# The rows of the first expert round made by float32 products with masks, in place of an indirect fetch

## The chip, the cores and the metric

The kernel runs on one core of a Trainium2 chip, in float32. The metric is the time of one execution on the device in microseconds. Its inputs are 512 tokens of width 1024 and the weights of one layer, among them those of 32 experts (three matrices of 1024 x 512 floats each, 201 MB in all), which are read once each from the memory outside the core.

## The reference

One layer: a gated merge of a spatial-gating branch and a sliding-window attention, and after it a mixture of experts. Only the second half matters here.

```python
hn = rmsnorm(h, norm_ffn_g[l])
glog = (xf @ w_rg + b_rg)                      # 4 groups, the best one is taken
elog = ...                                     # 8 experts in it, the best two are taken
combine = ...                                  # (512 tokens, 32 experts), two weights per token
for e in range(N_EXPERTS):
    h = silu(xf @ w_gate[e]) * (xf @ w_up[e])
    y = y + combine[:, e:e + 1] * (h @ w_down[e])
return rmsnorm(x + y, norm_final_g)
```

## The kernel before

The first 425 us compute the merge and the normed tokens `hn`. The router's logits follow, and VectorE makes from them the two experts and the two row numbers of every token. Then come rounds. A round takes two experts (in some rounds four), packs up to 64 of an expert's tokens into 64 columns of `packT`, and does on TensorE: the gate product (`project`, 8 blocks of 128 channels for each of two experts), the transposes of the weights (`turn_weights`), the up product (`project` again), the transposes of the activated rows (`turn_rows`), and the down product (`project_down`). The products of round i-1 are spread to the tokens (`spread`) inside round i.

The tokens of the first three rounds reach `packT` in this way: VectorE compares a row of numbers with the row numbers of the tokens and writes `masks` (`mask_rows`); TensorE multiplies these with the token numbers and so gets a token for each row (`number_rows`, one column); VectorE copies it as an integer to `row_token`; GpSimd fetches the 128 rows of 1024 floats from `hn_rows`, a copy of `hn` outside the core (`fetch_rows`); TensorE transposes them, four channel blocks for the left half and four for the right (`turn_fetched`); ScalarE copies the left half to `packT` (`copy_turned`, signal `pack_a`), VectorE the right half (`copy_right`, `pack_b`). Between the router and the first round TensorE runs products of no use (`fill`).

The order on each engine is the order in which the code is written. Nothing is planned by a table. The queue that matters beside the engines is SyncE's: it issues all loads of weights, one after the other, and waits ahead of a load until the buffer is free. From the first round on, the pieces of the buffers of round 0 come free by blocks of the gate and the up product (`gate_half_done`, `up_half_done`), by halves of the down product (`down_half_done`), and SyncE issues 256 to 1024 KB after each. The gate of expert 0 lies in four places: `gate_head`, `gate_third`, `gate_fourth` and `first_gate`; the semaphore `slot_loaded0` counts them together, and the first gate product waits for all of them. `R[6]` is the first half of the gate weights of round 1, and `first_down[1]` a part of the down weights of round 0.

Of the kernel before, what the change touches and what calls it, by code (L numbers as in the profile page):

```python
# [8 lines left out]
F32 = mybir.dt.float32  # L9
F32R = mybir.dt.float32r  # L10
BF16 = mybir.dt.bfloat16
# [6 lines left out]
P = 128  # L18
# [7 lines left out]
def build_block(nc, x, norm_mix_g, w_in, gate_bias, gmlp_ln_g, gmlp_ln_b, gmlp_w_s, gmlp_b_s,  # L26
# [118 lines left out]
    sort_cmp = at("sort_cmp", [P, SORTED, SORTED], F32, 192)  # L145
    order_cmp = at("order_cmp", [1, SORTED, SORTED], F32, 192)
# [57 lines left out]
    masks = at("masks", [P, 2, TT, 2 * P], F16, 192)  # L204
# [6 lines left out]
    with ctx:  # L211
# [165 lines left out]
        FIRST_LOADED = (96, 32, 32, 64)  # L377
# [42 lines left out]
        def _(sp):  # L420
# [189 lines left out]
        def _(pool):  # L610
# [40 lines left out]
            def fetch_rows(r):  # L651
                if r:
                    pool.wait_ge(left_turned, r)
                    pool.wait_ge(right_turned, r)
                pool.wait_ge(row_token_ready, r + 1)
# [5 lines left out]
            for r in range(3):  # L661
                fetch_rows(r)
# [3 lines left out]
        def _(pe):  # L666
# [276 lines left out]
            def number_rows(r, b):  # L943

                cols = slice(r % 2 * P, (r % 2 + 1) * P)
                for t in range(TT):
                    for k in range(2):
                        pe.wait_ge(masks_ready, 2 * TT * r + 2 * t + k + 1)
                        mm = pe.matmul(bank[b][:, 0:1], masks[:, k, t, cols], token_number[:, t:t + 1],
# [3 lines left out]
            def turn_fetched(r, n, b):  # L953

                pe.wait_ge(rows_landed, 16 * (r + 1))
# [32 lines left out]
            def project(line, slots, side, dst, done, packed=None, half_done=None, part_of=None, gathered=None, halves=(4,)):  # L988
# [5 lines left out]
                for c in range(KT):  # L994
                    if gathered is not None and c % 4 == 0:
# [117 lines left out]
            number_rows(0, 0)  # L1113
            for _ in range(4):
                fill(256, 4)
            number_rows(1, 1)
            for _ in range(7):
                fill(256, 4)
            for n in range(2):
                turn_fetched(0, n, 2 + n)  # L1120
            def run_round(i):
# [3 lines left out]
                if i >= 2 and i != OVER_AT:  # L1125
# [3 lines left out]
                        gathered=i + 1 if i < 4 else None, halves=[c1 for _, c1 in GATE_PARTS] if i == 0 else (4,))  # L1129
# [4 lines left out]
                turn_weights(main, odd)  # L1134
# [1082 lines left out]
```

## Time and profile before

| what | us |
|---|---|
| median of 3 runs | 901.89 |
| the runs | 901.86, 901.89, 903.61 |
| profiled execution, its own time | 901.98 |
| its span, first to last instruction | 900.1 |
| TensorE busy in the span | 848.4 |
| VectorE busy | 426.8 |
| ScalarE busy | 218.9 |

The page cuts the span into 40 slices of 22.5 us and shows for each the busy share of each engine and the rate of the transfers. The chain of waits follows the work back from the last instruction. A matmul in the profile is one pass: a float32 product of two operands is two passes, a transpose one. Times in the rows are counted from the start of the span. A megabyte in the rates is 1,000,000 bytes, and a KB of a transfer 1024 bytes.

### The profile page before, as it was taken

The page shows a single profiled execution, that of the slowest core. Times are in us where ns is not written, and L with a number is a line of the kernel's source. Part 1 is how long each engine was busy: PE and PEld are TensorE (multiplying, and loading weights), DVE is VectorE, ACT ScalarE, POOL GpSimd, SP SyncE. Part 2 cuts the span into 40 slices and gives each one's busy share as a digit, 9 for nine tenths or more (in the row PEclk, how much of TensorE's full clock was granted, in tenths as well). Part 3 has the DMA queues.
Part 4 walks back from the last instruction along what each step waited for, and adds up shares of the span by engine and source line. Part 5 has one row for each costly group of instructions (what it writes and reads, how often), then busy time and mean ns, then how long its engine had stood idle before and what let it go on. Part 6 is the DMA issues. An engine that isn't in the chain of part 4 may idle for free.

```text
span 900.1 us, 11366 instructions
## 1 busy us (share of the span) xinstructions
PE 848.4 (94%) x4609; PEld 550.2 (61%) x4609; DVE 426.8 (47%) x823; ACT 218.9 (24%) x400; POOL 7.9 (1%) x25
## 2 busy tenths in 40 slices
PE   8999999999999999999999969999994799999975
PEld 7888888877777888888734324544531353644632
DVE  5638325677675344436768144135133224335223
ACT  6322222564543222223211121110110100110104
POOL 0000000000000100000000000000000000000000
PEclk9999999999999999999999979999997899999998
DMA  8544312212123743694999999999999999999994
GB/s 295 142 96 111 107 48 94 94 48 82 60 94 68 216 121 94 256 404 166 339 376 406 421 428 427 425 427 429 427 427 427 429 426 427 427 428 426 429 408 177
DMA packets 71751, 250.53 MB, mean 278 GB/s; under 512 B 22888, under 2 KB 46480, under 8 KB 57744
## 3 DMA queue, kind: packets, MB, share of 16 engines
q1 hardware_dynamic: 71184, 248.18, 70.9%
q0 software_dynamic: 432, 1.57, 0.5%
q8 instruction: 38, 0.62, 0.3%
q14 instruction: 17, 0.14, 0.0%
q10 hardware_dynamic: 80, 0.02, 0.0%
HBM read 245.56 MB, written 4.20 MB: 277 GB/s over the span
## 4 chain that ended last, share of the span: by engine, by line
PE 82%; DMA 14%; DVE 2%; ACT 1%; issue 1%; SPq 0%; DVEq 0%; POOL 0%; POOLq 0%
PE bank L1000 16%; PE bank L694 9%; PE bank L696 9%; PE bank L695 9%; DMA R<-w_down 8%; PE bank L1059 7%; DMA R<-w_gate 5%; PE bank L721 2%; PE bank L723 2%; PE bank L722 2%; PE bank L966 2%; PE by_side L966 2%; PE bank L1046 2%; PE bank L1087 1%; PE bank L1088 1%; PE bank L807 1%
## 5 line engine op out<-in xcount | busy, mean ns | idle before, releaser
L1000 PE MATMUL bank<-R,packT 128*64 128x512 f32 (+1 forms) x972 | 183.9, 601 | 16.7 <-DMA R<-w_up 13.5
L1000 PEld LDWEIGHTS bank<-R,packT 128*64 128x64 f32 (+1 forms) x972 | 58.6, 128 | 123.8 <-issue 123.2
L1593 DVE TENSOR_TENSOR wlo<-raw,whi 128x2048 fp32r<-128x2048 f32 x33 | 75.5, 2287 | 84.8 <-ACT whi L1275 84.7
L694 PE MATMUL bank<-xnT_hi,whi 128*128 128x512 f32 x288 | 113.6, 394 | 0.0
L696 PE MATMUL bank<-xnT_hi,wlo 128*128 128x512 f32 x288 | 112.2, 389 | 0.0
L695 PE MATMUL bank<-xnT_lo,whi 128*128 128x512 f32 x288 | 112.1, 389 | 0.0
L1059 PE MATMUL bank<-R,actT 128*64 128x512 f32 (+1 forms) x384 | 74.7, 638 | 15.5 <-DMA R<-w_down 15.3
L1275 ACT ACTIVATE whi<-raw 128x2048 fp32r<-128x2048 f32 x33 | 63.0, 1909 | 68.1 <-PE by_side L696 33.8
L696 PEld LDWEIGHTS bank<-xnT_hi,wlo 128*128 128x128 f32 x288 | 54.1, 188 | 11.5
L694 PEld LDWEIGHTS bank<-xnT_hi,whi 128*128 128x128 f32 x288 | 54.1, 188 | 11.2 <-issue 0.6
L1059 PEld LDWEIGHTS bank<-R,actT 128*64 128x64 f32 (+1 forms) x384 | 22.7, 135 | 62.4 <-issue 61.8
L695 PEld LDWEIGHTS bank<-xnT_lo,whi 128*128 128x128 f32 x288 | 54.1, 188 | 10.7
L2071 DVE SCALAR_TENSOR_TENSOR y_lo<-bank,small,y_hi 128x512 fp32r<-128x512 f32 x26 | 19.3, 750 | 83.9 <-ACT y_hi L1476 83.9
L2080 DVE TENSOR_TENSOR h_tok<-bank,h_tok 128x512 f32<-128x512 f32 x84 | 52.2, 679 | 6.2 <-PE bank L1088 6.2
L2063 DVE TENSOR_TENSOR act_rows<-silu_g,bank 128x512 f32<-128x512 f32 x13 | 14.0, 1077 | 64.7 <-PE bank L1000 64.7
L2057 DVE TENSOR_REDUCE small<-bank 128x1 f32<-128x512 f32 x13 | 9.0, 692 | 75.3 <-PE bank L1017 75.3
L1476 ACT ACTIVATE y_hi<-bank,small 128x512 fp32r<-128x512 f32 x26 | 17.8, 688 | 108.2 <-PE bank L1059 92.2
L1471 ACT ACTIVATE actT<-by_side 128x512 f32<-128x512 f32 x13 | 7.8, 599 | 125.7 <-PE by_side L1024 125.7
L1087 PE MATMUL bank<-y_hi,onehotT 128*128 128x512 f32 x84 | 35.0, 417 | 0.7 <-ACT packT L1458 0.7
L1088 PE MATMUL bank<-y_lo,onehotT 128*128 128x512 f32 x84 | 33.0, 392 | 0.0
L1302 ACT ACTIVATE probs<-probs,small 128x128 f32<-128x128 f32 (+1 forms) x64 | 24.5, 385 | 27.6 <-DVE small L1661 27.6
L1463 ACT ACTIVATE silu_g<-bank 128x512 f32<-128x512 f32 x12 | 7.2, 598 | 88.9 <-PE bank L1000 88.9
(399 smaller groups left out, 1318.3 us busy)
## 6 DMA issues: line engine op xcount, KB each, us to landing
R<-w_up SPq DMA_DIRECT2D x27, 2048.0 KB, 19.7
R<-w_gate SPq DMA_DIRECT2D x24, 2048.0 KB, 23.7
R<-w_down SPq DMA_DIRECT2D x21, 2048.0 KB, 23.8
raw<-w_in SPq DMA_DIRECT2D x17, 1024.0 KB, 5.1
R<-w_down SPq DMA_DIRECT2D x13, 1024.0 KB, 15.3
R<-w_gate SPq DMA_DIRECT2D x10, 1024.0 KB, 9.0
R<-w_up SPq DMA_DIRECT2D x6, 1024.0 KB, 9.8
raw<-w_in SPq DMA_DIRECT2D x20, 256.0 KB, 4.6
```

The lines of the kernel that those rows point to most:

```text
L694: pe.matmul(dst, hi_w, hi_x, start=start, stop=False)
L695: pe.matmul(dst, hi_w, lo_x, start=False, stop=False)
L696: return pe.matmul(dst, lo_w, hi_x, start=False, stop=stop)
L966: mm = pe.matmul(bank[PACK_BANKS[c // 2]][:, (c % 2) * 2 * P:(c % 2 + 1) * 2 * P], part[:, t, c, :], onehot[:, t, :], start=(t == 0 and pa ...
L1000: mm = pe.matmul(dst[s * w:(s + 1) * w, :], packT[:, side, c, s * w:(s + 1) * w], part_of(s, c) if part_of else slots[s // 2].tiles[s % 2] ...
L1059: mm = pe.matmul(bank[5 + n][s * w:(s + 1) * w, :], actT[:, c, s * w:(s + 1) * w], slots[s // 2].tiles[s % 2][:, c * D + n * 512:c * D + ( ...
L1087: pe.matmul(dst, onehotT[odd][:, t * P:(t + 1) * P], y_hi[:, n * 512:(n + 1) * 512], start=True, stop=False)
L1088: pe.matmul(dst, onehotT[odd][:, t * P:(t + 1) * P], y_lo[:, n * 512:(n + 1) * 512], start=False, stop=True).then_inc(line.spread_done, 1)
L1275: act.activation(whi[c % 2][:, :], raw[c % 2][:, :], ACT.Copy).then_inc(hi_split, 1)
L1302: act.activation(row, row, ACT.Exp, bias=neg_max[s % 2][:, r:r + 1], accum_out=denom[s % 2][:, r:r + 1])
L1593: dve.tensor_tensor(wlo[c % 2][:, :], raw[c % 2][:, :], whi[c % 2][:, :].bitcast(F32), ALU.subtract).then_inc(lo_split, 1)
L2080: dve.tensor_tensor(part, bank[spread_banks(line, i)[n][t]][:, :], part, ALU.add).then_inc(line.h_added, 1)
```

## The change

The rows of round 0 are no longer fetched. VectorE writes `onehot_first`, a float32 mask of 128 rows for each of the four token tiles, which is the sum of the comparisons with the first and the second row number (`first_mask` and a fused operation). TensorE multiplies `hn` with it, 4 token tiles by 8 channel blocks (`gather_first`), which gives the packed and transposed rows directly. The left half (16 products) and a quarter of the right half (4) stand ahead of the gate; the other 12 products stand between block 3 and block 4 of the gate (`between`). The fetches of rounds 1 and 2 stay, with their own masks. The products of no use between the router and round 0 are gone, but for the first three. In round 0 the transposes of the weights are moved behind the up product, and on VectorE `row_weights` behind `act_on_rows`. On SyncE `R[6]` is loaded by one transfer at the place of its first half, and `first_down[1]` no longer stands behind the wait for `ranks_read`. The tiles of the sort become BF16 and move by 2 KB to make room.

```diff
-    sort_cmp = at("sort_cmp", [P, SORTED, SORTED], F32, 192)
+    sort_cmp = at("sort_cmp", [P, SORTED, SORTED], BF16, 194)
...
-        FIRST_LOADED = (96, 32, 32, 64)
+        FIRST_LOADED = (96, 32, 32, 48)
...
-            sp.dma_start(R[6][:, 0:4 * DE], flat(w_gate, 2)[:, 0:4 * DE]).then_inc(slot_loaded[3], 16)
+            sp.dma_start(R[6][:, :], flat(w_gate, 2)).then_inc(slot_loaded[3], 16)
             sp.wait_ge(masks_ready, 1)
             sp.dma_start(gate_fourth[:, :], flat(w_gate, 0)[:, 3 * DE:4 * DE]).then_inc(slot_loaded[0], 16)
-            sp.wait_ge(ranks_read, 1)
-            sp.dma_start(R[6][:, 4 * DE:8 * DE], flat(w_gate, 2)[:, 4 * DE:8 * DE]).then_inc(slot_loaded[3], 16)
...
+            def gather_first(n, t0=0, t1=TT):
+
+                for t in range(t0, t1):
+                    pe.wait_ge(masks_ready, t + 1)
+                    for c in range(4):
+                        mm = pe.matmul(bank[2 + n][:, c * P:(c + 1) * P], hn[:, t, 4 * n + c, :], onehot_first[:, t, :],
+                                       start=(t == c == 0), stop=(t == TT - 1), skip_group_check=True)
+                if t1 == TT:
+                    mm.then_inc((left_turned, right_turned)[n], 1)
...
                 for c in range(KT):
+                    if between is not None and c == 4:
+                        between()
...
-            number_rows(0, 0)
-            for _ in range(4):
-                fill(256, 4)
+            pe.wait_ge(hn_ready, TT)
+            gather_first(0)
             number_rows(1, 1)
-            for _ in range(7):
-                fill(256, 4)
-            for n in range(2):
-                turn_fetched(0, n, 2 + n)
+            gather_first(1, 0, 1)
...
-                if i == 0:
-                    pe.wait_ge(first_weights, 1)
+                        between=None if i else lambda: gather_first(1, 1))
...
+                if i == 0:
+                    pe.wait_ge(first_weights, 1)
+                    turn_weights(main, odd)
...
+            for t in range(TT):
+                if t < TT - 1:
+                    first_mask(t + 1)
+                dve.wait_ge(choices_spread, 3 + t)
+                dve.scalar_tensor_tensor(out=onehot_first[:, t, :], in0=spaced_iota[:, 0:P], scalar=row_second[:, t:t + 1],
+                                         in1=onehot_first[:, t, :], op0=ALU.is_equal, op1=ALU.add).then_inc(masks_ready, 1)
+            mask_rows(1, spaced_short)
```

On TensorE, from the last three products of no use that both kernels share to the first gate product, the kernel before has:

```order
L1109 MATMUL by_side<-h_tok,ident 128x256 x3
L949 MATMUL bank<-token_number,masks 128x1 [waits masks_ready] x8
L1109 MATMUL by_side<-h_tok,ident 128x256 x4
L949 MATMUL bank<-token_number,masks 128x1 [waits masks_ready] x8
L1109 MATMUL by_side<-h_tok,ident 128x256 x7
L957 MATMUL bank<-ident,rows 128x128 [waits rows_landed]
L957 MATMUL bank<-ident,rows 128x128 x3
L957 MATMUL by_side<-ident,rows 128x128 [waits rows_landed]
L957 MATMUL by_side<-ident,rows 128x128 x3
L1000 MATMUL bank<-gate_head,packT 64x512 [waits pack_a,slot_loaded0]
```

And the changed kernel, from the end of the left products to the fifth block of the gate:

```order
L963 MATMUL bank<-onehot_first,hn 128x128 x3
L947 MATMUL bank<-token_number,masks 128x1 [waits masks_ready] x8
L963 MATMUL by_side<-onehot_first,hn 128x128 [waits masks_ready]
L963 MATMUL by_side<-onehot_first,hn 128x128 x3
L1010 MATMUL bank<-gate_head,packT 64x512 [waits pack_a,slot_loaded0]
...
L1010 MATMUL bank<-gate_fourth,packT 64x512
L1010 MATMUL bank<-R_92,packT 64x512
L963 MATMUL by_side<-onehot_first,hn 128x128 [waits masks_ready]
L963 MATMUL by_side<-onehot_first,hn 128x128 x3
...
L1010 MATMUL bank<-first_gate,packT 64x512 [waits pack_b]
```

The wait for `rows_landed` is gone ahead of the gate, and a wait for `pack_b` stands right behind the last right products, inside the gate.

SyncE's queue at this place, the kernel before:

```order
L498 DMA gate_head<-w_gate 128x1024 [waits hsq_summed]
L500 DMA gate_third<-w_gate 128x512 [waits logits_done]
L501 DMA R_97<-w_gate 128x2048
L503 DMA gate_fourth<-w_gate 128x512 [waits masks_ready]
L505 DMA R_97<-w_gate 128x2048 [waits ranks_read]
L506 DMA first_down_106<-w_down 128x2048
```

And the changed kernel:

```order
L499 DMA gate_head<-w_gate 128x1024 [waits hsq_summed]
L501 DMA gate_third<-w_gate 128x512 [waits logits_done]
L502 DMA R_97<-w_gate 128x4096
L504 DMA gate_fourth<-w_gate 128x512 [waits masks_ready]
L505 DMA first_down_106<-w_down 128x2048
```

`R_97` is `R[6]`. All of it stands ahead of `gate_fourth` now, where half of it did.

## Rows read from the trace of the kernel before

**Rows 1.** The page, rate of the transfers in the span's 40 slices.

```profile
GB/s 295 142 96 111 107 48 94 94 48 82 60 94 68 216 121 94 256 404 166 339 376 406 421 428 427 425 427 429 427 427 427 429 426 427 427 428 426 429 408 177
```

**Rows 2.** Stretches: length, busy PE, PEld, DVE, ACT, POOL, clock, DMA share, GB/s.

```profile
424.00:426.00 2.00, 2.00 (x13) 1.73 (x12) 1.76 (x3) 2.00 (x4) 0.00 (x0) 1.00 0.00 0
426.00:442.00 16.00, 16.00 (x117) 12.53 (x117) 11.41 (x47) 4.76 (x8) 0.00 (x0) 0.89 0.95 343
442.00:450.00 8.00, 6.31 (x40) 4.99 (x40) 7.59 (x24) 1.47 (x4) 1.10 (x1) 1.00 0.82 285
442.00:472.40 30.40, 27.77 (x144) 13.61 (x144) 21.71 (x75) 4.09 (x7) 2.04 (x2) 1.00 0.94 352
472.00:475.00 3.00, 3.00 (x16) 1.20 (x14) 2.63 (x15) 1.38 (x2) 0.00 (x0) 1.00 0.92 355
520.00:600.00 80.00, 69.98 (x373) 34.00 (x373) 29.89 (x50) 10.35 (x16) 0.00 (x0) 0.94 1.01 428
```

**Rows 3.** The chain of waits, at 509 us: start, us, what.

```profile
509.47 19.92 DMA R<-w_down
```

**Rows 4.** The chain of waits, from 441 to 476 us.

```profile
442.79 5.41 DMA rows<-hn_rows,row_token
...
448.94 0.61 ACT packT L1458
...
449.68 7.09 PE bank L1000 x32
...
457.35 7.04 PE bank L1000 x32
...
466.99 7.09 PE bank L1046 x32
```

**Rows 5.** Instructions of VectorE: start, us, line, operation, idle time before.

```profile
435.52 0.29 DVE L1893 SCALAR_TENSOR_TENSOR route<-gcand,logits 128x128 f32<-128x128 f32 x1
...
440.12 1.39 DVE L1921 TENSOR_SCALAR masks<-spaced_short,small 128x128 f16<-128x128 f16 x8
...
450.00 0.69 DVE L2086 COPY packT<-by_side 128x512 f32<-128x512 f32 x1
...
451.73 0.41 DVE L1964 TENSOR_SCALAR weight_a<-spaced_iota,small 128x256 f32<-128x256 f32 x1 [0.28 <-PE bank L1000]
...
481.57 0.69 DVE L2057 TENSOR_REDUCE small<-bank 128x1 f32<-128x512 f32 x1 [1.04 <-PE bank L1017]
...
488.88 1.08 DVE L2063 TENSOR_TENSOR act_rows<-silu_g,bank 128x512 f32<-128x512 f32 x1 [0.71 <-PE bank L1000]
```

**Rows 6.** The chain, four float32 products of 128x128 by 128 columns, eight passes.

```profile
132.12 0.89 PE bank L855 x8
```

**Rows 7.** Transfers issued from 425.5 to 441 us: count, KB each, us to landing.

```profile
R<-w_gate SPq DMA_DIRECT2D x2, 1024.0 KB
hn_rows<-hn SPq DMA_DIRECT2D x4, 512.0 KB, 7.6
ninth<-w_up SPq DMA_DIRECT2D x1, 1024.0 KB, 8.7
gate_head<-w_gate SPq DMA_DIRECT2D x1, 512.0 KB
gate_third<-w_gate SPq DMA_DIRECT2D x1, 256.0 KB
gate_fourth<-w_gate SPq DMA_DIRECT2D x1, 256.0 KB
```

**Rows 8.** Transfers issued from 442 to 470.5 us, second and last of eight rows.

```profile
R<-w_down SPq DMA_DIRECT2D x3, 512.0 KB, 6.3
...
rows<-hn_rows,row_token POOLq DMA_INDIRECT x2, 6.7
```

**Rows 9.** Pairs of 1024 KB issued at 413.1 to 413.5 and at 470.8 us.

```profile
ninth<-w_up SPq DMA_DIRECT2D x1, 1024.0 KB, 7.1
...
R<-w_gate SPq DMA_DIRECT2D x2, 1024.0 KB, 9.1
```

More of the change, by code:

```diff
@@ L144, in build_block @@
     act_rows = at("act_rows", [P, FT, P], F32, 202)
-    sort_cmp = at("sort_cmp", [P, SORTED, SORTED], F32, 192)
-    order_cmp = at("order_cmp", [1, SORTED, SORTED], F32, 192)
+    sort_cmp = at("sort_cmp", [P, SORTED, SORTED], BF16, 194)
+    order_cmp = at("order_cmp", [1, SORTED, SORTED], BF16, 194)
     weight_b = at("weight_b", [P, 2 * P], F32, 205)
@@ L203, in build_block @@
     row_token = at("row_token", [P, 3], I32, 219.6875)
-    masks = at("masks", [P, 2, TT, 2 * P], F16, 192)
+    onehot_first = at("onehot_first", [P, TT, P], F32, 192)
+    masks = at("masks", [P, 2, TT, P], F16, 194)
     spaced_short = at("spaced_short", [P, 2 * P], F16, 206)
@@ L660, in _ @@
             pool.wait_ge(hn_stored, 16 * (TT + 1))
-            for r in range(3):
+            for r in (1, 2):
                 fetch_rows(r)
@@ L943, in number_rows @@
             def number_rows(r, b):
-                cols = slice(r % 2 * P, (r % 2 + 1) * P)
                 for t in range(TT):
                     for k in range(2):
-                        pe.wait_ge(masks_ready, 2 * TT * r + 2 * t + k + 1)
-                        mm = pe.matmul(bank[b][:, 0:1], masks[:, k, t, cols], token_number[:, t:t + 1],
+                        pe.wait_ge(masks_ready, TT + 2 * TT * (r - 1) + 2 * t + k + 1)
+                        mm = pe.matmul(bank[b][:, 0:1], masks[:, k, t, :], token_number[:, t:t + 1],
                                        start=(t == k == 0), stop=(t == TT - 1 and k == 1))
@@ L953, in turn_fetched @@
             def turn_fetched(r, n, b):
-                pe.wait_ge(rows_landed, 16 * (r + 1))
+                pe.wait_ge(rows_landed, 16 * r)
                 for c in range(4 * n, 4 * n + 4):
@@ L986, in turn_gathered, with project @@
                 mm.then_inc((left_turned, right_turned)[n], 1)
-            def project(line, slots, side, dst, done, packed=None, half_done=None, part_of=None, gathered=None, halves=(4,)):
+            def project(line, slots, side, dst, done, packed=None, half_done=None, part_of=None, gathered=None, halves=(4,), between=None):
                 for slot in slots:
@@ L1128, in run_round @@
                         half_done=gate_half_done if i < 3 else None, part_of=None if i else first_gate_part,
-                        gathered=i + 1 if i < 4 else None, halves=[c1 for _, c1 in GATE_PARTS] if i == 0 else (4,))
-                if i == 0:
-                    pe.wait_ge(first_weights, 1)
+                        gathered=i + 1 if i < 4 else None, halves=[c1 for _, c1 in GATE_PARTS] if i == 0 else (4,),
+                        between=None if i else lambda: gather_first(1, 1))
                 if i == OVER_AT:
                     pe.wait_ge(main.h_added, 8 * i)
-                turn_weights(main, odd)
+                if i:
+                    turn_weights(main, odd)
                 if i == 1:
@@ L1920, in mask_rows, with first_mask @@
                     for k, row in enumerate((row_first, row_second)):
-                        dve.tensor_scalar(masks[:, k, t, cols], numbers[:, cols], row[:, t:t + 1], None,
+                        dve.tensor_scalar(masks[:, k, t, :], numbers[:, cols], row[:, t:t + 1], None,
                                           ALU.is_equal).then_inc(masks_ready, 1)
             def number_rows(r, b):
-                dve.wait_ge(tokens_summed, r + 1)
+                dve.wait_ge(tokens_summed, r)
                 dve.tensor_copy(row_token[:, r:r + 1], bank[b][:, 0:1]).then_inc(row_token_ready, 1)
             pick_rows(ranks)
-            mask_rows(0, spaced_short)
+            def first_mask(t):
+                dve.tensor_scalar(onehot_first[:, t, :], spaced_iota[:, 0:P], row_first[:, t:t + 1], None,
+                                  ALU.is_equal).then_inc(choices_spread, 1)
+            first_mask(0)
+            for t in range(TT):
[5 more added lines that the diff above has]
+            mask_rows(1, spaced_short)
             dve.tensor_reduce(v1, in_group, AX.X, ALU.max).then_inc(choices_spread, 1)
-            number_rows(0, 0)
-            mask_rows(1, spaced_short)
             then(dve.tensor_reduce(gmax, glog, AX.X, ALU.max))
@@ L2118, in _ @@
                         copy_pack(over, OV_PAIRS // 2)
-                row_weights(main, i, i % 2)
+                if i:
+                    row_weights(main, i, i % 2)
                 if i == 1:
@@ L2125, in _ @@
                 if i == 0:
+                    row_weights(main, i, i % 2)
                     copy_right(1, 3)
```

9 lines of the change are left out of this document (5 added, 4 removed).

## The prediction
> **What bounds the kernel now.** I read the forty slices of the page first. The line of rates is the one to look at: a slice is 22.5 us, and from the twenty-third on (some 495 us) the transfers move 421 to 429 GB/s in every slice up to the last two [rows 1]. The table by stretch comes next [rows 2]: from 520 to 600 us the DMA share is 1.01 at 428 GB/s, while TensorE is busy for only 69.98 of 80 us. In that part the stream of expert weights sets the time, and TensorE sits waiting for a landing in it, for instance for the 19.92 us of a w_down transfer that the chain passes through at 509.47 [rows 3]. What the change does to the end is therefore not the time it frees on TensorE. It is how much earlier the weight stream reaches the state in which it is never short of issued work.
>
> Before about 482 the stream isn't full: 285 GB/s from 442 to 450, 352 from 442 to 472.4 as a whole, 355 from 472 to 475 [rows 2]. In that part SyncE may issue a transfer only when TensorE has finished with a piece of a buffer, so there the chain of TensorE matters. Its pieces around the change are in [rows 4]: the fetch of the first round's rows is 5.41 us of it from 442.79, then come four transposes, ScalarE's copy (0.61), the gate at 449.68, the weights' transposes, the up product from 457.35 to 464.39, act_rows, and the down product at 466.99.
>
> **The change, part by part.** On TensorE, the three fills end and the left products start when the first mask is there. VectorE is through with the pick of rows when its masks start, at 440.12 [rows 5]. A mask now takes an is_equal and a fused is_equal-and-add over 128 columns in float32. Neither shape is in the trace with these operands; the nearest are 0.17 us apart for float16 (eight in 1.39 us) and 0.29 us for a fused operation of 128 float32 columns [rows 5]. I take 0.2 and 0.3: the first mask at 440.8 (two is_equal stand ahead of the first add), the rest 0.5 us apart (0.17 and 0.29 would make it 0.46; even 0.8 would stay below the 0.89 us that four products of 128x128 by 128 float32 columns take, [rows 6]). So TensorE sets the pace: 4 x 0.89 = 3.56 us, left half ready at 444.4, eight number products of 0.3 us in all (an estimate, since 1-column products wait for nothing there), one quarter of the right half of 0.89 us, and TensorE is free for the gate at 445.5 to 445.6. ScalarE's copy (0.61 us, [rows 4]) is over at 445.0 and hides in that. By this alone the gate would start 449.68 - 445.5 = 4.2 us earlier (the 5.41 us of the fetch and what stands around it, less 4.5 us of products).
>
> The gate also needs gate_fourth, and here the order on SyncE speaks against the change: R6 is now issued whole (2048 KB) ahead of it, where before half of it (1024 KB) stood there. At 424 to 426 the transfers stand at 0 GB/s [rows 2], so I can count from empty. From 425.72 to 440.41, 6144 KB are issued, gate_fourth the last of them [rows 7]; that is 6.29 MB. From 426 to 442, 343 x 16 = 5.49 MB are moved [rows 2]. 0.80 MB remain, 1.9 us at the 421 GB/s of the full stream: gate_fourth is in at 443.9 in the kernel before, long ahead of the need. With another 1.05 MB ahead of it, it is 2.5 us later: 446.4, and with some 0.3 us for the end of the last of 16 engines 446.7. The bounds are 445.5 (it does not delay) and 449.2 (first_down's second half, now issued 0.5 us behind it instead of after the ranks are read, shares the engines with it). I take 446.7, by the bytes.
>
> Then: four gate blocks at 7.09/8 = 0.886 us each, 446.8 to 450.35; twelve right products, 3 x 0.89 = 2.67 us, to 453.0; VectorE's copy of the right half, 0.69 us [rows 5] and some 0.1 us around it, during which TensorE has nothing, to 453.8. VectorE is free for it: it is through with its sort at 450.00 now, and its masks cost it 1 us more at most. Four gate blocks end at 457.35, where the gate ended at 456.77 before. The up product follows at once, since the 0.59 us of weight transposes is moved behind it: 457.4 + 7.04 = 464.4, against 464.39. Row weights are not late: VectorE is through with the copy at 453.8; 1.1 us of small operations (450.69 to 451.73 now) and twelve of at most 0.43 us, of which [rows 5] shows the first, make 460.1, and they are asked for at 464.4.
>
> Behind the up product, act_rows (1.07 us from 464.49) used to cover the 0.9 us of fetched transposes (eight, at half of the 0.89/4 of a product, since a transpose is one pass and a float32 product two). Now TensorE does 12 transposes there, 0.59 + 0.9 = 1.5 us, so the down product starts 2.9 us after the up product, against 2.60 [rows 4]. The down product starts at 467.3 instead of 466.99: **0.3 us later**, in spite of the 5.41 us that the fetch gave back. Where it goes: the gate starts 2.9 us earlier, not 4.2, for gate_fourth; of these, the products and the copy inside the gate take 2.67 + 0.8 and the moved weight transposes give back 0.59; and 0.3 is lost behind the up product. VectorE's row weights now stand behind act_rows (1.3 us more ahead of the final rows), but it idles 1.04 and 0.71 us in round 1 [rows 5], which takes all of this.
>
> **From there to the end.** The stream gains from the front: gate blocks 0, 1 and 3 are done 2 to 3 us earlier and their w_down pieces with them, and one fetch of 0.52 MB (1.2 us) is gone. But the piece behind gate block 5 comes at 455.6 against 454.9, so the stream runs dry in between, and what it did early is lost in waiting. What counts is the least, over the later issues, of (how much the stream still had queued in the kernel before) plus (how much earlier the issue comes). The tightest is the pair issued at 470.82 behind half of the down product. Counted by bytes: 6144 KB are issued up to 441 [rows 7] and 9728 KB from there to 470.5 (eighteen transfers in eight rows: two w_gate of 1024 KB, three w_down of 512, and so on to the two fetches, [rows 8]; 512 KB for each of the two fetches), 16.25 MB; moved up to 472.4 are 5.49 + 352 x 30.4 = 10.70, 16.19 MB in all [rows 2]. 0.06 MB or 0.15 us were queued when its data started; the dip to 355 GB/s says the same. Counted by landing: a 1024 KB transfer of this pair took 9.1 us, and the second of such a pair at 413 us, on a nearly empty stream, 7.1 us [rows 9], which makes 2.0 us queued on the slowest engine. So the end moves by -0.15 + 0.3 = 0.15 us later by the one and 2.0 - 0.3 = 1.7 us earlier by the other. I take the middle, **0.8 us earlier**: 901.98 (the profiled execution, 900.1 of span and 1.9 around it; 0.09 above the median of 901.89) less 0.8 is 901.2 us. The bounds of gate_fourth make it 2 to 3 us more either way, below. Everything else is hidden: BF16 for the sort is VectorE's own time ahead of a copy that waits for the right products; the fetch of round 1 starts some 4.5 us earlier and is not awaited; the tail behind 880 us is untouched.
>
> **Rivals.**
> - *The stream does follow (faster).* gate_fourth is not late and the queue is as deep as the landings say. The gate starts at 445.5, the up product ends at 463.1, the down product starts at 466.0, 1.0 us earlier; with 1.6 us of the 2.0 queued that is 2.6 us, 899.4. For it: the landings of [rows 9], by which the queue is never empty for its slowest engine. Against it: the byte count at 442.
> - *gate_fourth is later still (slower).* Its place is the wait at the head of the gate; its price is one for one, since TensorE has nothing else. With first_down's half on the same engines it lands at 449.2, 2.5 us behind my sum; the down product is then 2.8 us late and the queue holds 0.15, 904.6. It decides from a landing at about 448.4, with no queue to give. For it: R6 whole and first_down are 3 MB issued within 6 us, and the fetch of round 1 now starts inside. The Trainium skill (DMA: Bandwidth & Descriptors, "Queues, rings and completion order") says that each DMA engine takes descriptors in ring order, while a semaphore increment waits for all earlier writes of that engine; the first half of that rule is my sum, the second would make gate_fourth wait for R6 but not for first_down. No row here shows gate_fourth's landing.
> - *Nothing reaches the end.* The stream ends where it ended, whatever the first round does: 902.0.
>
> **How the numbers follow.** My forecast 0.50 (own range 900.3 to 902.2), no change at all 0.12, the faster rival 0.24, the slower one 0.14. A change under 0.2% (1.8 us) can't be told from none; so faster 0.24, within 0.62, slower 0.14. The range reaches somewhat past the faster rival and most of the way to the slower: 899.0 to 903.9.
>
> **What would show it.** The gate's first product at 446.8 with the slot's transfer as its releaser (445.5 without it, by the faster rival); 0.8 us of idle TensorE in the middle of the gate, released by VectorE's copy; up product ending within 0.7 us of 464.4; down product within 0.7 us of 467.3; a stretch around 453 to 457 with a clearly lower transfer rate than the 352 GB/s of before; and a rate at full level from 482 on as before. The forecast is wrong if the down product starts over 1.5 us earlier, or if the first stretch at full rate starts over 2 us earlier or later than before.

## The result and the profile after

The changed kernel takes 904.58 us (median of 17 runs, 902.37 to 906.11) against 901.5 us for the kernel before in the same set (17 runs, 899.85 to 904.48). The ratio is 1.0036 with a 95% interval of 1.0028 to 1.0043: 3.25 us **slower**, outside the forecast of 901.2 and above its range. The profiled execution took 905.23 us with a span of 903.4, against 901.98 and 900.1 before: 3.3 us more, so the profile shows what the times show.

The profile after runs some 0.7 us ahead of the one before in its first part (SyncE issues the first transfer behind the merge at 424.98 instead of 425.72, and TensorE starts the router at 424.79 instead of 425.53). To compare an instant up to the gate, add 0.7 to it; I call that "in the frame of before".

First the page's line of rates, in slices of 22.6 us. It answers to [rows 1].

```profile
GB/s 294 150 96 114 94 47 94 94 48 94 48 94 93 211 100 94 289 411 159 363 262 409 420 427 427 428 427 427 428 427 427 428 427 427 429 428 425 428 408 175
```

From the twenty-third slice on nothing has changed: 420 to 429 GB/s, up to the last two slices. The loss lies in front of it. Next the chain of waits of the kernel after (start, us, what), which answers to [rows 4]:

```profile
439.94 7.88 DMA gate_fourth<-w_gate
447.86 5.35 PE bank L1010 x16
453.21 2.89 PE by_side L963 x24
456.19 0.70 DVE packT L2104
456.94 10.52 PE bank L1010 x48
467.46 0.59 PE bank L1027 x4
...
470.09 7.09 PE bank L1056 x32
```

The fetch of the rows is gone from the chain, and a landing of 256 KB stands in its place: gate_fourth takes 7.88 us and arrives at 447.82. The down product starts at 470.09 where it started at 466.99. TensorE's own instructions show the two sides of that wait (the bracket is the idle time before an instruction and what ended it):

```profile
440.06 3.81 PE L963 MATMUL bank<-onehot_first,hn 128*128 128x128 f32 x32 [0.58 <-DVE onehot_first L1948]
447.86 0.64 PE L1010 MATMUL bank<-gate_head,packT 128*64 128x512 f32 x1 [2.82 <-DMA gate_fourth<-w_gate]
456.94 0.64 PE L1010 MATMUL bank<-first_gate,packT 128*64 128x512 f32 x1 [0.85 <-DVE packT L2104]
```

The same stretch by time (PE, weight load, VectorE, ScalarE, GpSimd busy; granted clock; DMA share; GB/s), which answers to [rows 2]:

```profile
426.00:442.00 16.00, 14.26 (x117) 12.03 (x117) 11.83 (x50) 4.19 (x7) 0.00 (x0) 1.00 1.00 354
442.00:448.00 6.00, 3.18 (x35) 2.98 (x35) 4.90 (x17) 2.30 (x4) 1.78 (x1) 1.00 0.99 413
448.00:450.00 2.00, 2.00 (x8) 0.59 (x8) 1.93 (x3) 0.00 (x0) 0.00 (x0) 0.73 0.86 334
450.00:452.00 2.00, 2.00 (x6) 0.49 (x4) 0.09 (x1) 0.00 (x0) 0.00 (x0) 0.50 0.61 213
456.00:460.00 4.00, 3.15 (x16) 1.06 (x17) 3.60 (x13) 0.00 (x0) 0.00 (x0) 1.00 0.11 23
442.00:472.40 30.40, 26.00 (x149) 13.19 (x149) 17.20 (x52) 4.10 (x7) 1.78 (x1) 0.94 0.77 283
```

Two things are to be seen. Behind the 2.82 us of waiting the granted clock is 0.73 and then 0.50 (1.2 of 2.4 GHz), and the first four gate blocks take 5.35 us where four blocks at the speed of the kernel before take 3.55. And the rate, 352 GB/s from 442 to 472.4 before [rows 2], is 283 now: 69 x 30.4 = 2.1 MB that a stream of 427 GB/s must make up in 4.9 us at the back. The deepest hole is from 456 to 460, where 23 GB/s are left of 341: SyncE waits there for gate blocks that come late. The span grew by 3.3; the kernel before had the 0.52 MB of its first fetch to move in that stretch, 1.2 us of the difference.

### The profile page after: what moved, and what is told of

It reads as the page before. It is cut to its first block, busy times and chain, and to the rows that moved or that the text cites. A ratio compares the mean times of both kernels' runs of the same rounds, so it can differ in the third digit from the quotient of the medians.

```text
span 903.4 us, 11415 instructions
## 1 busy us (share of the span) xinstructions
PE 849.4 (94%) x4635; PEld 550.4 (61%) x4635; DVE 426.8 (47%) x822; ACT 219.0 (24%) x400; POOL 7.6 (1%) x24
## 4 chain that ended last, share of the span: by engine, by line
PE 80%; DMA 14%; DVE 3%; ACT 1%; issue 1%; SPq 0%; DVEq 0%
PE bank L1010 16%; PE bank L693 9%; PE bank L695 9%; PE bank L694 9%; DMA R<-w_down 8%; PE bank L1069 7%; DMA R<-w_gate 5%; PE bank L722 2%; PE bank L720 2%; PE bank L721 2%; PE bank L974 2%; PE by_side L974 2%; PE bank L1056 2%; PE bank L1097 1%; PE bank L1098 1%; PE bank L806 1%
## 5 line engine op out<-in xcount | busy, mean ns | idle before, releaser
L1010 PE MATMUL bank<-R,packT 128*64 128x512 f32 (+1 forms) x972 | 186.2, 605 | 15.0 <-DMA R<-w_up 13.8
```

Of the source, the lines that this page charges most:

```text
L1010: mm = pe.matmul(dst[s * w:(s + 1) * w, :], packT[:, side, c, s * w:(s + 1) * w], part_of(s, c) if part_of else slots[s // 2].tiles[s % 2] ...
```

## The experiments

All ratios are against the kernel before, run beside each kernel on the same chip. "Down" is where the down product starts in the profile (each in its own time; the first parts of two profiles can stand up to 0.8 us apart), "rate" the transfers' from 442 to 482 and from 420 to 520 us.

| kernel | median us (n) | ratio, 95% interval | down | rate 442-482, 420-520 | span |
|---|---|---|---|---|---|
| before | | 1 | 466.99 | 360, 359 | 900.1 |
| after | 904.58 (17) | 1.0036 [1.0028, 1.0043] | 470.09 | 312, 341 | 903.4 |
| e9_after_again | 904.21 (7) | 1.0035 [1.0023, 1.0046] | 472.26 | 298, 333 | 905.0 |
| e4_before_r6 | 906.01 (5) | 1.0052 [1.0038, 1.0066] | 472.29 | 301, 337 | 905.7 |
| e5_held | 904.4 (4) | 1.0049 [1.0032, 1.0066] | 468.40 | 334, 349 | 900.2 |
| e3_fills | 902.97 (11) | 1.0021 [1.0011, 1.0031] | 468.46 | 327, 348 | 900.2 |
| e8_late_down | 902.0 (11) | 1.001 [1.0001, 1.0019] | 467.02 | 345, 354 | 898.9 |
| e6_sp_before | 900.81 (10) | 1.0003 [0.9994, 1.0013] | 466.35 | 353, 358 | 898.5 |
| e7_fourth_early | 900.15 (11) | 1.0 [0.9991, 1.0009] | 466.06 | 353, 359 | 897.6 |
| e1_r6_split | 900.31 (11) | 0.9997 [0.9985, 1.0008] | 466.63 | 353, 356 | 898.3 |
| e10_early_all | 900.7 (11) | 0.9995 [0.9986, 1.0004] | 464.46 | 351, 358 | 899.0 |
| e11_split_all | 899.61 (11) | 0.9986 [0.9977, 0.9995] | 464.47 | 367, 363 | 897.5 |
| e2_all_ahead | 899.27 (11) | 0.9985 [0.9976, 0.9994] | 464.40 | 365, 365 | 897.4 |

The profiled run of before is about 1 us above its median in the later sets (900.65 and 901.01), so for small differences the ratio decides and not a span against 900.1. The profile is one execution of each kernel, and not always a typical one: that of e9 took 2.6 us more than the median of its kernel and that of e4 1.4 us more, those of e5, e8 and e3 took 2.5, 1.4 and 1.0 us less. Spans and starts of the down product in the table carry this.

### Is it the order on SyncE?

**e1_r6_split**: the kernel after, with R6 in halves again, the second behind gate_fourth.

```
-sp.dma_start(R[6][:, :], flat(w_gate, 2))
+sp.dma_start(R[6][:, 0:4 * DE], flat(w_gate, 2)[:, 0:4 * DE])
 sp.wait_ge(masks_ready, 1)
 sp.dma_start(gate_fourth[:, :], ...)
+sp.dma_start(R[6][:, 4 * DE:8 * DE], flat(w_gate, 2)[:, 4 * DE:8 * DE])
 sp.dma_start(first_down[1][:, :], ...)
```

(The number in `FIRST_LOADED` follows the count of transfers; it is not shown.)

> The changed kernel, but R6 is loaded in two halves again, the second one behind gate_fourth (without the wait for the ranks). Everything else as changed. Theory Q (the queue: R6's 1024 KB ahead of gate_fourth made it land 2.5 us later, and the wait for it lowered TensorE's clock): gate_fourth lands some 2.5 us earlier, about 445.3 instead of 447.82; TensorE waits 0.3 us or less instead of 2.82; the granted clock stays at 1.00 from 448 to 452; the down product starts at 465.5 to 466.5 instead of 470.09, and the kernel is 2.5 to 4.5 us faster than the changed one, about the time of the kernel before or 1 us under it. Theory P (the float32 products themselves and the halves are what costs): the gate still starts at 447 or later, or the down product stays behind 468.5, and the time stays within 1 us of the changed kernel.

The chain of waits of this kernel:

```profile
440.72 5.34 DMA gate_fourth<-w_gate
446.10 3.65 PE bank L1011 x16
...
466.63 7.09 PE bank L1057 x32
```

The loss is gone: 0.9997. gate_fourth takes 5.34 us instead of 7.88, and the four gate blocks behind it 3.65 instead of 5.35. The half of R6 is still issued at once behind gate_fourth, so what stands ahead of gate_fourth is what counts.

**e4_before_r6** does the reverse: the kernel before, with the row fetch and no mask product at all, with only SyncE's order of the changed kernel.

```
-sp.dma_start(R[6][:, 0:4 * DE], flat(w_gate, 2)[:, 0:4 * DE])
+sp.dma_start(R[6][:, :], flat(w_gate, 2))
 sp.wait_ge(masks_ready, 1)
 sp.dma_start(gate_fourth[:, :], ...)
-sp.wait_ge(ranks_read, 1)
-sp.dma_start(R[6][:, 4 * DE:8 * DE], ...)
 sp.dma_start(first_down[1][:, :], ...)
```

> The kernel before with only the change on SyncE's queue: R6 by one transfer ahead of gate_fourth, first_down's second half without the wait for the ranks. Theory Q: gate_fourth lands at about 448 here too, but the gate starts only at 449.68 behind the fetch, so nothing is late: the down product at 467.0 within 0.4 us, time within 0.5 us of the kernel before. If R6 and first_down slow the fetch of the rows, which shares the engines, the gate starts 1 to 2 us later and the time is 1 to 2 us longer. If the later dryness of the stream is what decides and not TensorE's chain, it is 1 us or more faster.

Its chain of waits, and a stretch by time:

```profile
442.38 8.53 DMA rows<-hn_rows,row_token
452.92 9.14 PE bank L998 x32
472.29 7.09 PE bank L1044 x32
```

```profile
452.00:456.00 4.00, 4.00 (x13) 1.53 (x13) 1.34 (x6) 1.88 (x2) 0.94 (x1) 0.50 0.22 29
```

I expected a change of at most half a microsecond, or 1 to 2 us if the fetch is slowed, and was wrong by 3 to 4: the ratio is 1.0052, 4.7 us and the largest loss of all. The fetch of the rows takes 8.53 us where it took 5.41 [rows 4]. All of R6 and first_down are now issued by 440.9, ahead of the fetch at 442.38; in the kernel before, the second half of R6 and first_down were issued at 444.57 and 444.94, behind it. TensorE waits longer, the clock is 0.50 from 452 to 456, and the gate takes 9.14 instead of 7.09. So the new order on SyncE costs either kernel 3 to 5 us, by different transfers.

**e6_sp_before** is the third corner: the kernel after, with SyncE's queue exactly as before.

```
-sp.dma_start(R[6][:, :], flat(w_gate, 2))
+sp.dma_start(R[6][:, 0:4 * DE], ...)
...
+sp.wait_ge(ranks_read, 1)
+sp.dma_start(R[6][:, 4 * DE:8 * DE], ...)
 sp.dma_start(first_down[1][:, :], ...)
```

> The changed kernel with SyncE's queue exactly as before: half of R6, gate_fourth, wait for the ranks, other half of R6, first_down. It shows where gate_fourth lands in the kernel before, which no instruction there shows. By my count of bytes 443.9, so that nothing waits for it and the gate starts at 445.1 on ScalarE's copy. If a fixed delay of about 2 us stands behind the bytes (Theory F), it lands at 446.0, as in the kernel with R6 split, and the gate waits 0.8 us. By Theory S it lands a little earlier than 446.1, since nothing is issued behind it. The time lies within 1 us of the kernel with R6 split (0.3 us under the kernel before).

Its chain of waits:

```profile
440.02 5.75 DMA gate_fourth<-w_gate
445.81 3.65 PE bank L1012 x16
466.35 7.09 PE bank L1058 x32
```

1.0003 [0.9994, 1.0013]: with the old order on SyncE, the products in place of the fetch change nothing that can be measured. The loss of the change goes with SyncE's order.

### Which part of the order, and what the wait is made of

**e5_held**: the kernel after, with first_down held back until the ranks are read.

```
 sp.dma_start(gate_fourth[:, :], ...)
+sp.wait_ge(ranks_read, 1)
 sp.dma_start(first_down[1][:, :], ...)
```

> The changed kernel with first_down's second half held back behind the wait for the ranks, as in the kernel before; R6 stays whole ahead of gate_fourth. gate_fourth landed at 447.82 in the changed kernel and 446.1 with half of R6 behind it, in both 1.8 to 2.2 us later than the bytes ahead of it give. Theory S (what is issued behind it shares the engines and delays its end): held back, it lands 1 to 2 us earlier, at 446 to 447, and the down product and the time come down by 1 to 3 us, part of it the clock. Theory F (strict order, and my sum was off by the rate or a fixed delay behind the bytes): landing at 447.8 within 0.3 us, time within 0.5 us of the changed kernel.

Its chain of waits:

```profile
440.58 7.25 DMA gate_fourth<-w_gate
447.87 3.65 PE bank L1011 x16
468.40 7.09 PE bank L1057 x32
```

With the wait SyncE issues nothing behind gate_fourth until 445.34, 2.5 us before it lands; in the kernel after, first_down follows 0.4 us behind. From the issue of R6 to the landing it is 12.8 us here and 13.0 in the kernel after, but 10.7 in e1 and 10.95 in e6, where half of R6 stands ahead. **What is queued behind a transfer didn't delay it; what is ahead did**, by some 2.1 us for 1024 KB. The profile of e5 shows no fallen clock and a span of 900.2 (901.93 in all):

```profile
448.00:452.00 4.00, 4.00 (x20) 1.48 (x20) 2.63 (x4) 0.00 (x0) 0.00 (x0) 1.00 0.94 329
```

But its timed runs have a median of 904.4 (four runs, 901.93 to 906.47), and the profile is the fastest of them. So it may not stand for the kernel's other runs.

**e3_fills**: the kernel after, with TensorE kept busy by products that nobody reads while it waits for gate_fourth.

```
 gather_first(1, 0, 1)
+for _ in range(7):
+    fill(256, 4)
```

> The changed kernel with seven products of no use (256 columns, 0.43 us each at the full clock, 3.0 us in all) right ahead of the gate, where TensorE waits for gate_fourth; nothing else. It prices the clock alone. Theory Q with the clock: the gate starts at 447.9 as before, all at 1.00 instead of 0.50 to 0.73 from 448 to 452; the first four blocks take 3.55 us instead of 5.35, and the down product starts 1.6 to 1.9 us earlier, at 468.3; the kernel is 1.5 to 2 us faster than the changed one. Without the clock as a cause: 0 to 0.3 us slower.

The chain, and the stretch from 448 on by time:

```profile
444.97 3.02 PE by_side L1119 x14
448.00 3.58 PE bank L1010 x16
468.46 7.09 PE bank L1056 x32
```

```profile
448.00:450.00 2.00, 2.00 (x10) 0.69 (x12) 1.93 (x3) 0.00 (x0) 0.00 (x0) 1.00 0.86 339
450.00:452.00 2.00, 2.00 (x12) 0.78 (x9) 0.01 (x1) 0.00 (x0) 0.00 (x0) 1.00 0.78 284
```

The gate starts no earlier (448.00 against 447.86), but the clock stays at 1.00, the four blocks take 3.58 instead of 5.35, and the down product comes at 468.46 instead of 470.09. The ratio falls from 1.0036 to 1.0021: about 1.4 us of the 3.25 are the clock alone. What is left, 1.9 us, goes with the late landing, since e6 and e1, where gate_fourth lands early, are at 1.0003 and 0.9997.

**e9_after_again** is the kernel after, unaltered, beside e10 and e11.

> The changed kernel once more, unaltered, for a second profile of it. In the first, TensorE waited 2.82 us for gate_fourth and the granted clock then was 0.50 from 450 to 452; the kernel with first_down held back waited 2.18 us in its profile and kept 1.00. Theory K (the clock falls in most executions of the changed kernel, after the same wait): the second profile shows 0.4 to 0.8 for some 3 us behind the gate's start, four gate blocks in about 5.3 us, and a time near 905. Theory L (the fall comes by chance in some executions alone, since its start against the wait varies): if the profile shows 1.00 throughout, the four blocks take 3.6 us, the down product starts at about 468.3, and this execution takes about 902 to 903; then the clock is worth some 1.8 us in those executions that have it, and the times of the kernel spread over about 3 us, as they do (902.37 to 906.11).

1.0035 again. Its chain and a stretch by time:

```profile
440.78 8.06 DMA gate_fourth<-w_gate
448.88 6.50 PE bank L1010 x16
```

```profile
448.00:452.00 4.00, 3.12 (x8) 0.99 (x10) 2.83 (x4) 0.00 (x0) 0.00 (x0) 0.50 0.69 254
452.00:456.00 4.00, 4.00 (x16) 1.39 (x13) 0.00 (x0) 0.00 (x0) 0.00 (x0) 0.67 0.41 126
```

The clock fell here too, for longer: 6.50 us for the four blocks and a span of 905.0. This profile is the slowest of e9's seven executions (906.78), so the two profiles of one program, 903.4 and 905.0, show how far it spreads; the four blocks took 1.15 us longer in the second. The fall around a wait is shown three times (after, e4, e9). Where products fill the wait the clock is 1.00 behind it: in e3, which differs by them alone, and in e2, e8, e10 and e11. Why it stayed up behind the 2.18 us wait of e5's profile is open.

A busy TensorE is no proof against a fall, though. The kernel before has one while TensorE is never idle, and so have e1, e4, e5, e7 and e9 (0.89 for 426 to 442 in each, as in [rows 2]), while the seven other profiles have 1.00 there:

```profile
434.00:438.00 4.00, 4.00 (x9) 1.87 (x9) 3.20 (x11) 0.11 (x1) 0.00 (x0) 0.57 1.02 418
```

What decides on that one is open too.

### Where the end follows from

**e2_all_ahead**: the kernel after, with the whole right half of the products ahead of the gate, none inside it.

```
-gather_first(1, 0, 1)
+gather_first(1)
...
-between=None if i else lambda: gather_first(1, 1))
+between=None)
```

> The changed kernel, but all 16 right products stand ahead of the gate, none inside it; SyncE's queue as changed. Theory Q: gate_fourth still lands at 447.8, and the twelve products (2.67 us) now fill the wait of 2.82 us, so the gate starts at about 448 at the full clock with both halves ready: no drop to half clock, no wait of 0.85 us inside the gate; the gate ends at about 455.0 to 455.5 instead of 460.4, the down product starts at about 465, and the kernel is 3 to 5 us faster than the changed one. Theory P: the products cost their time wherever they stand, so the down product stays at 469 to 470 and the time does not change by more than 1 us.

Its chain of waits:

```profile
439.93 7.85 DMA gate_fourth<-w_gate
447.82 13.96 PE bank L1010 x64
464.40 7.09 PE bank L1056 x32
```

gate_fourth lands just as late as in the kernel after, and the gate starts at the same 447.8. But the products fill the wait, so the clock doesn't fall and no copy splits the gate: gate and up product are one run of 13.96 us, and the down product starts 5.7 us earlier than in the kernel after. 0.9985 [0.9976, 0.9994], 1.3 us below the kernel before: this is a version that **beats both** (e11, below, is the other). Hence putting the first gate's left blocks ahead of the right half of the products bought nothing here: it pulled work forward towards data that hadn't landed.

**e8_late_down**: e2 with six `fill(256, 4)` between the up product and the weights' transposes, to move the down product alone.

> The kernel with all products ahead of the gate (down product at 464.4, time 1.35 us under the kernel before), with six products of no use (2.6 us) between the up product and the transposes of the weights. Gate and up keep their times, and so all that SyncE issues behind them; only what is issued from the down product on comes 2.6 us later, the down product at 467.0, where the kernel before has it. Theory D (the pair of transfers behind half of the down product is where the stream is empty, the end follows it one for one): the time rises by 2 to 2.6 us, to 0.6 to 1.2 us over the kernel before. Theory E (what the stream gains up to the up product is kept, since the slowest engine has 2 us queued at the down product): it rises by less than 1 us and stays below the kernel before.

Its chain of waits:

```profile
447.87 13.88 PE bank L1010 x64
461.75 2.79 PE by_side L1119 x12
467.02 7.09 PE bank L1056 x32
```

The down product is 2.62 us later than in e2 and the ratio goes from 0.9985 to 1.001, 2.25 us. By the times the end follows the down product nearly one for one in this range, at this place of the stream; the two profiled executions, 897.4 and 898.9, are only 1.5 us apart.

**e7_fourth_early**: the kernel after, with gate_fourth's tile at another address so that it can be issued ahead of R6. That address lies over the tile of the fetched rows, so round 1's fetch has to wait for the first four gate blocks.

```
-gate_fourth = at("gate_fourth", [P, DE], F32, 209.5)
+gate_fourth = at("gate_fourth", [P, DE], F32, 134)
...
+sp.dma_start(gate_fourth[:, :], ...)
 sp.dma_start(R[6][:, :], flat(w_gate, 2))
 sp.wait_ge(masks_ready, 1)
-sp.dma_start(gate_fourth[:, :], ...)
...
+if r == 1:
+    pool.wait_ge(gate_half_done, 3)
```

> The changed kernel with gate_fourth in another place in memory (the one that the rows of round 1 take later), so that its load needs no wait for the masks and stands behind gate_third, ahead of R6; the fetch of round 1 waits until the fourth gate block is done. Twelve products still stand inside the gate. Theory Q: the gate starts at 445.0, on ScalarE's copy alone, 2.8 us earlier than in the changed kernel and at the full clock; the down product at 465.3 to 465.6, that is 4.6 us earlier. The end follows it one for one down to about that of the kernel before and by half below it, if the kernels so far are a guide (down product at 472.3, 470.1, 468.5, 466.6, 464.4 and +4.7, +3.2, +1.9, -0.3, -1.4 us): 0.8 us under the kernel before. If the later fetch is late for its transposes at 462.5, the down product comes 1 to 3 us later than that.

Its chain of waits:

```profile
445.60 3.58 PE bank L1012 x16
452.91 10.52 PE bank L1012 x48
466.06 7.09 PE bank L1058 x32
```

The wait is gone and the loss with it (1.0), but the 0.8 us of gain that I expected isn't seen, though the down product starts 0.9 us earlier than before. (0.8 us is 0.9991, the edge of the interval, so it isn't excluded either.)

**e10_early_all** (e7 with all products ahead) and **e11_split_all** (e1 with all products ahead) show what e7's place for the tile may cost.

> gate_fourth in the early place, ahead of R6, and all products ahead of the gate. TensorE has all products done at 447.5 to 447.8 and nothing to wait for. The kernel with all products ahead and gate_fourth late started its gate at 447.82 too, so the down product comes at 464.2 to 464.5 here as well. If TensorE's chain is all that counts, the time equals that kernel's, 1.2 to 1.5 us under the kernel before. If the spread of landings of gate_fourth cost that kernel something in its other executions, this one is up to 1 us better.

> R6 in two halves with gate_fourth between them, and all products ahead of the gate. gate_fourth lands at about 446, some 1.7 us before TensorE asks for it, so that no execution waits. The down product at 464.3 to 464.6 and the time within 0.5 us of the two other kernels with all products ahead: 1.2 to 1.5 us under the kernel before, or up to 1 us better than the one in which gate_fourth lands just in time.

Both have TensorE in the same place to 0.01 us: the down product at 464.46 and 464.47. Yet e10 is at 0.9995 and e11 at 0.9986, with medians of 900.7 and 899.61 in the same set and spans of 899.0 and 897.5. The two intervals overlap, but all eleven runs of e11 lie below 900, and only three of e10's eleven do. My expectation for e10, 1.2 to 1.5 us under the kernel before, missed, and by TensorE's chain alone it can't be explained. GpSimd's instructions in e10, and the stretch behind 448 by time:

```profile
452.42 1.12 POOL L657 DMA_INDIRECT rows<-hn_rows,row_token  x1 [154.76 <-PE bank L1012]
```

```profile
448.00:450.00 2.00, 2.00 (x10) 0.66 (x12) 1.93 (x3) 0.00 (x0) 0.00 (x0) 1.00 0.20 79
450.00:452.00 2.00, 2.00 (x12) 0.72 (x10) 1.79 (x9) 0.00 (x0) 0.00 (x0) 1.00 0.78 238
```

The same two views of e11:

```profile
445.32 1.77 POOL L656 DMA_INDIRECT rows<-hn_rows,row_token  x1 [147.65 <-DVE row_token L1937]
```

```profile
448.00:450.00 2.00, 2.00 (x10) 0.65 (x12) 1.93 (x3) 0.00 (x0) 0.00 (x0) 1.00 0.84 328
450.00:452.00 2.00, 2.00 (x12) 0.71 (x10) 1.79 (x9) 0.00 (x0) 0.00 (x0) 1.00 0.86 295
```

e10's fetch of round 1 is issued 7 us later, behind its added wait, and from 448 to 452 the stream has little else: 158 GB/s on average against 311. The 0.52 MB of the fetch are moved later, when the stream has other work. From 442 to 482 it is 351 against 367 GB/s, 0.64 MB; e10 had moved 0.16 MB more by 442 (363 against 353 GB/s from 426), so about 0.5 MB or 1.1 us at 427 GB/s are missing, and the medians differ by 1.1 us, the spans by 1.5. So these kernels are best read in this way: **the end is set by the bytes that haven't moved when the stream becomes full, not by the down product as such**; the down product decides it only as far as it releases buffers. The table points the same way: rates of 365, 349 and 333 GB/s from 420 to 520 go with spans of 897.4, 900.2 and 905.0, and 32 GB/s x 100 us are 3.2 MB or 7.5 us at 427, against 7.6 measured; single kernels lie up to about 1.3 us off that line, as much as single executions spread. (The kernel before and e4 move 0.52 MB more in that window for the same progress, for the first fetch.) That the held fetch is the cause for e10 and e7 is read from the traces of e10 and e11; a version of e10 without the wait wasn't tried, since the two tiles share their bytes, and e10 and e11 differ in SyncE's order as well. So the cause is argued here, not shown.

## Why the prediction was wrong

**The step that failed is the landing of gate_fourth**, put at 446.7 (bounds 445.5 to 449.2) on the way to "the gate's first product at 446.8". It came at 447.82, 448.5 in the frame of before, 1.8 us later. The price of what stands ahead was near: 1024 KB more were put at 2.5 us and measured 2.1. The term that was mis-sized is "some 0.3 us for the end of the last of 16 engines": it is about 2 us. e6, with the order of before, shows it: 353 x 16 = 5.65 MB are moved by 442, the other 0.64 MB of the 6.29 take to about 443.6 at 400 GB/s, and gate_fourth lands at 445.77, 2.1 us behind. From 440.4 to 444.77 SyncE issues nothing in e6, so the trace shows how the last bytes go:

```profile
443.00:444.00 1.00, 1.00 (x18) 0.99 (x16) 0.33 (x2) 0.32 (x3) 0.00 (x0) 1.00 0.52 205
444.00:445.00 1.00, 1.00 (x13) 0.93 (x10) 0.74 (x4) 0.98 (x2) 0.00 (x0) 1.00 0.11 45
445.00:445.40 0.40, 0.12 (x2) 0.00 (x0) 0.40 (x1) 0.40 (x1) 0.23 (x1) 1.00 0.07 26
445.40:445.70 0.30, 0.00 (x0) 0.00 (x0) 0.30 (x1) 0.30 (x1) 0.30 (x1) 1.00 0.00 0
```

(The stretches have the columns of [rows 2].) The DMA engines don't end together. Their busy share is 0.52, then 0.11, then 0.07, about one engine of 16, until 445.4; then nothing moves until the next transfer's bytes start at 445.7, behind its issue at 444.77. So some 1.8 of the 2.1 us are the last engine, which ends later than the mean, and the rest, under 0.4, is the landing behind its last byte. In the kernel after it is 354 x 16 = 5.66 MB of 7.34 by 442, 4.1 us more at 413 GB/s, 446.1, and the landing 1.8 us behind that; the share of the last engine in it can't be read there, since first_down follows at once. I had called the landing of the kernel before "long ahead of the need"; by e6 it was at 446.4 in its frame, still ahead of the 449.68 where the gate started, but by 3 us and not by six. The Trainium skill (DMA: Bandwidth & Descriptors, "Latency and other measured facts") speaks of an access to memory that takes 0.2 us on average and up to 2 us under high load, and of the receipt for written data as the main part of a transfer's fixed cost. In e6 at most 0.4 of the 2.1 us can be such a receipt, and 1.8 are an engine that ends late; where the two differ, the measurement decides.

**The second miss is a term that the sum did not have: the clock.** "Four gate blocks at 7.09/8 = 0.886 us each, 446.8 to 450.35" is 3.55 us; e3, e7 and e5 measured 3.58 to 3.65 at a clock of 1.00. The kernel after measured 5.35 at 0.73 and 0.50, e9 6.50. I forecast a wait of 1.2 us, and asked of no wait what the clock does behind it. With the 2.82 us that came, it is 1.8 us in the profile and about 1.4 in the times (e3).

**The third is the choice in the middle.** The count of the queue by bytes gave 0.15 us of slack, the count by landings 2.0, and I took the mean. By the bytes, a down product that is d late makes the end d - 0.15 late. The down product came at 470.09, 3.1 us later than before, and the span grew by 3.3; e8 gives 2.25 for 2.62. The byte count was the better one. The time behind a transfer's bytes can't be what misled the count by landings, since it stands in both of its terms, 9.1 and 7.1 us; the 2.0 us between them may be one engine's lag, as in e6, but no run here shows it.

The rest, step by step:

- Masks and left products: the products start at 440.06 (440.8 in the frame of before, forecast 440.8) and TensorE is free for the gate at 445.05 (445.7, forecast 445.5 to 445.6). Right.
- "Twelve right products, 3 x 0.89 = 2.67 us": 2.89. The copy inside the gate: 0.85 us idle, released by VectorE's packT, forecast 0.8. Right to 0.3 us together.
- "The down product starts 2.9 us after the up product": 467.46 to 470.09, 2.63. The weights' transposes behind the up product were priced 0.3 us too high.
- These add up: 1.8 (landing) + 1.8 (clock) + 0.3 (products and copy) - 0.3 (behind the up product) = 3.6, and 467.3 + 3.6 = 470.9, which is 470.09 and the 0.7 to 0.8 us of the frame.
- "A stretch around 453 to 457 with a clearly lower transfer rate": 133 GB/s from 453 to 457, and 23 from 456 to 460. Seen, but deeper than meant, and going on behind it.
- "The forecast is wrong if the down product starts over 1.5 us earlier": it started later. I had named a bound on the early side only for a step whose risk lay on the late side.

**The rivals.** *Nothing reaches the end* and *the stream does follow* are out. The slower rival, *gate_fourth is later still*, named the place, the sign and, at 904.6, nearly the time of 904.58, with a chance of 0.14. That the time fits is luck in good part, as its mechanism was wrong: it blamed first_down's share of the engines, and e5 takes first_down away with 0.2 us of effect on the landing. Its landing of 449.2 would have cost 2.5 us, the landing of 448.5 cost 1.8, and the clock, which it didn't have, made up the rest. I had quoted the queue rule of the Trainium skill for it (DMA: Bandwidth & Descriptors, "Queues, rings and completion order"): descriptors in ring order, so nothing behind gate_fourth should delay it. The traces agree, to 0.2 us, with 12.8 and 13.0 us from R6's issue to the landing with and without that wait, and 10.7 and 10.95 where R6's half is behind.

The chance of 0.14 was too low for a second reason: the prediction weighed the products, which cancel against the fetch, as the change, and SyncE's order as a side effect. e4 and e6 show that the side effect was all of it, within the 1.2 us that e6's interval leaves.

## What to carry to other kernels

When a transfer is issued behind more bytes, price its landing as bytes ahead over the rate plus the time until the last engine has ended and the landing is signalled (here about 2 us in all), and take that time from a transfer in the trace whose bytes can be counted. Do not put dependent work in front of other work to start it sooner when what it needs hasn't landed: put all ready work into the wait (e2), which hides it and here kept TensorE's clock up. If a stream of weights sets the end, count the bytes moved by the time it becomes full, every transfer in it, beside the instants of one engine.

## What the runs showed of the hardware

- Behind a wait of 2.82 us TensorE's granted clock was 0.73 and then 0.50 over 2 us each, and four gate blocks took 5.35 us instead of 3.58; in another execution of the same kernel, after 3.00 us, they took 6.50. Behind 2.18 us in e5's profile it stayed at 1.00. In the kernel before it was 0.57 from 434 to 438 while TensorE was busy all the time.
- A fetch of 512 KB of rows by GpSimd took 5.41 us with half of R6 issued ahead of it and the rest 1.8 us behind its start [rows 4], and 8.53 us with the whole of it and first_down issued ahead (e4).
- A 256 KB load landed 13.0 us after the issue of the load ahead of it with, and 12.8 us without, 1024 KB issued right behind it in SyncE's queue.
- The 16 DMA engines did not end a row of queued loads together: in e6 their busy share fell from 0.52 to 0.11 and 0.07 over 2.4 us, and the load landed 0.4 us behind the last byte.
- A float32 product of 128x128 by 128 columns shows as two matmuls: 32 of these took 3.81 us, so that a product is 0.24 us.
